# Twelve half gate tiles and seventeen top-k rounds placed at other steps of a sample attention loop

### What is the reference?

```python
h_in = h @ w_in                      # q, k, v of three branches, indexer columns, gate logits (3 x 1024)
o_sb  = stick_breaking_attention(q_sb, ks_sb, vs_sb, pos, k_pos)      # 6 heads x 64, cumulative products
o_fox = forgetting_attention(q_fox, ks_fox, vs_fox, g_q, g_all, pos, k_pos)   # softmax with a decay bias
# DSA: scores of the indexer choose TOPK = 528 // 4 = 132 keys of every row
isc = sum_h relu(q_idx @ k_idx) * w_idx
vals, idx = lax.top_k(isc, 132)
o_dsa = softmax(q_dsa @ k_sel * scale) @ v_sel
y = einsum('btnc,ncd->btnd', stack(o_sb, o_fox, o_dsa), w_branch)
merged = sum(sigmoid(gate_logit) * y, axis=branch)      # gate_logit: b, t, 3, 1024
out = merged @ w_out
```

### What does the change do?

It alters two tables and nothing else: `GATE_UNIT` says in which step each half of tiles 18 to 23 is computed (step 18 stands for the place after the loop), `ROUND_S` how many top-k rounds follow in which step. The halves stay twelve and the rounds seventeen.

```diff
-GATE_UNIT = {u: (18 + i // 2, i % 2) for i, u in enumerate((0, 1, 2, 4, 5, 7, 9, 11, 13, 15, 17, 18))}
+GATE_UNIT = {u: (18 + i // 2, i % 2) for i, u in enumerate((1, 3, 5, 7, 9, 10, 12, 13, 15, 16, 17, 18))}
 ROUND_P = {0: 2, 2: 3, 3: 3}
-ROUND_S = {0: 1, 1: 2, 2: 2, 3: 1, 4: 2, 5: 2, 6: 1, 7: 2, 8: 2, 9: 2}
+ROUND_S = {0: 1, 1: 2, 2: 1, 3: 2, 4: 1, 5: 2, 6: 1, 7: 2, 8: 2, 9: 3}
```

### What does the profiler show before the change?

One profiled execution on the slowest core, in us unless ns is written; L12 is line 12 of the kernel. 1 busy time (PEld: TensorE's weight loads), 2 busy tenths in 40 slices (PEclk: granted clock), 3 DMA queues, 4 the chain that ended last, 5 costly groups with the idle time before them and its releaser, 6 DMA issues.

```text
span 2462.0 us, 41376 instructions
## 1 busy us (share of the span) xinstructions
PE 2378.9 (97%) x17120; PEld 2049.1 (83%) x17120; DVE 1213.7 (49%) x2576; ACT 565.4 (23%) x1304; POOL 154.6 (6%) x292
## 2 busy tenths in 40 slices
PE   7999999999999999999999999999999899999998
PEld 6999996885666589999989999878656565999998
DVE  3566432533665425565255663335265844366742
ACT  3000022114544322001130000211235431410011
POOL 0000000000037100000000000000000560000000
PEclk8999999999999999999999999999999999999999
DMA  8355233762379442442424543448424993323232
GB/s 319 105 185 182 95 128 134 240 221 95 116 258 313 152 150 103 172 165 94 136 103 172 184 138 108 145 149 260 164 93 158 295 299 118 112 73 134 95 116 73
DMA packets 299915, 390.84 MB, mean 159 GB/s; under 512 B 33773, under 2 KB 245609, under 8 KB 299730
## 3 DMA queue, kind: packets, MB, share of 16 engines
q1 hardware_dynamic: 275746, 333.91, 40.6%
q0 software_dynamic: 16896, 45.43, 5.6%
q10 hardware_dynamic: 7088, 8.87, 1.0%
HBM read 378.54 MB, written 9.62 MB: 158 GB/s over the span
## 4 chain that ended last, share of the span: by engine, by line
PE 86%; DMA 5%; ACT 3%; DVE 2%; SPq 1%; POOL 1%; issue 1%; ACTq 0%; DVEq 0%; POOLq 0%
PE PS L719 28%; PE PS L766 12%; PE PS L972 6%; PE PS L1209 4%; PE PS L920 4%; PE PS L866 3%; PE PS L702 3%; PE PS L646 3%; PE PS L686 2%; DMA QKT<-cache_fox_k 2%; PE PS L822 2%; PE PS L942 2%; PE PS L814 2%; PE PS L1231 2%; PE PS L1223 2%
## 5 line engine op out<-in xcount | busy, mean ns | idle before, releaser
L719 PE MATMUL PS<-OT,RING 128*128 128x192 f32 x1216 | 222.5, 326 | 0.0
L719 PE MATMUL PS<-H,RING 128*128 128x192 f32 x1216 | 211.7, 327 | 0.0
L719 PE MATMUL PS<-OT,QR 128*128 128x192 f32 x1216 | 210.0, 326 | 0.0
L719 PEld LDWEIGHTS PS<-OT,RING 128*128 128x128 f32 x1216 | 201.8, 190 | 0.0
L719 PEld LDWEIGHTS PS<-H,RING 128*128 128x128 f32 x1216 | 198.0, 190 | 3.5 <-issue 3.2
L719 PEld LDWEIGHTS PS<-OT,QR 128*128 128x128 f32 x1216 | 199.7, 190 | 0.0
L972 PE MATMUL PS<-H,RING 128*128 128x384 f32 x480 | 160.9, 490 | 0.0
L1337 ACT ACTIVATE QR<-QR 128x384 f32<-128x384 f32 x76 | 39.8, 524 | 509.2 <-DVE QR L1905 509.2
L972 PEld LDWEIGHTS PS<-H,RING 128*128 128x128 f32 x480 | 89.1, 190 | 61.4 <-issue 4.7
L1684 POOL DMA_DIRECT2D QR<-cache_sb_v x16 | 12.9, 805 | 1737.2 <-DVE QR L2233 1661.4
L719 PE MATMUL PS<-H,QR 128*128 128x192 f32 x608 | 111.2, 326 | 0.0
(11 more groups left out here) (309 smaller groups left out, 4238.8 us busy)
## 6 DMA issues: line engine op xcount, KB each, us to landing
RING<-ffn_w_in SPq DMA_DIRECT2D x80, 1024.0 KB, 7.2
RING<-w_in SPq DMA_DIRECT2D x64, 768.0 KB, 6.3
QR<-w_ada SPq DMA_DIRECT2D x34, 1024.0 KB, 9.7
BIG<-w_ada SPq DMA_DIRECT2D x34, 1024.0 KB, 10.5
RING<-ffn_w_out SPq DMA_DIRECT2D x32, 768.0 KB, 4.6
RING<-ffn_w_out SPq DMA_DIRECT2D x32, 640.0 KB, 5.3
QR<-cache_sb_v POOLq DMA_DIRECT2D x16, 768.0 KB, 6.5
QKT<-cache_sb_k SPq DMA_DIRECT2D x16, 768.0 KB, 4.7
```

Source lines behind the costliest of these rows:

```text
L719: mm = pe.matmul(PS[:, bank, GROUP[g]], a[:, k, :], x[:, k, :], start=(k == 0), stop=(k == 3))
```

### What were the times without the change?

| | |
|---|---|
| median of 3 runs (lowest to highest) | 2464.46 us (2463.84 to 2467.98) |
| profiled execution, its span | 2463.8 us, 2462.0 us |
| PE busy | 2378.9 us (97%) |
| DVE busy | 1213.7 us (49%) |
| ACT (ScalarE) busy | 565.4 us (23%) |
| mean granted TensorE clock | 0.993 of full speed |

### What was predicted before the run?

It took PE as nearly full and DVE's rounds as equally binding early; per layer -1.7 + 5.5 - 0.9 + 1.75 = up to +4.7 us, taken as +3.2 (+6.5 in two), giving 2471 us, between 2461 and 2478 us.

### What happened to the run time?

The kernel needs nearly the same time, 0.38% more.

| | before | after |
|---|---|---|
| median (lowest to highest) of 8 runs | 2465.56 us (2462.6 to 2468.41) | 2474.85 us (2467.85 to 2476.17) |
| ratio, 95% interval | | 1.0038 [1.0029, 1.0047] |
| span of the profiled execution | 2462.0 us | 2471.7 us |

The change made the kernel 9.3 us slower. The page of the changed kernel shows the same work in a longer span; PE's busy time differs by 0.3 us.

What follows compares the result with a forecast made beforehand.

Steps and rivals of the forecast that it cites:

- The early saving: Steps 0 to 5 of the sample loop: with DVE's rounds as bound, the loop is 1.7 us ahead at step 6, not 5.5.
- this lead is kept: From step 6 on: the 1.7 us gained early enters the layer's sum in full, as -1.7 us.
- The third round in step 9: Step 9, nearly full of DVE work: one more top-k round adds up to 1.75 us a layer and makes the mask later.
- The two halves added late: Steps after 9: two more half tiles cost their 5.5 us a layer, of which 0.9 us comes back.
- hidden waits: Halves hide 0.46 us waits for turned probabilities in steps 10, 12, 16 and uncover one in step 11: 0.9 us back.
- the wait of 1.23 us in step 12 stays: Step 12: this wait stands ahead of the place of the added half, so the half does not hide it.
- the likeliest side: Whole kernel: slower by over 0.2%, chance 0.58, against 0.28 for within 0.2% and 0.14 for faster by over 0.2%.
- The strongest other side: Late halves give bias and cache loads time, late waits vanish, DVE isn't binding early: near 2458 us; faster by over 0.2%: 0.14.

### Why the forecast came near the time, and which of its steps failed

**The main cause.** Taking gate matmuls out of steps 0 to 8 of the sample loop saved nothing there, and the same matmuls cost time in the later steps. The change takes 5.5 us of matmuls and one top-k round a layer out of steps 0 to 8, and these became 0.37 and 1.84 us longer in the two layers. Up to step 6 the top-k rounds on DVE leave PE a lead of only 1.57 and 0.72 us. In step 6 PE needs the keys of a cache whose load is queued behind 1.5 MB of gate weights. In layer 0 this load landed 49.05 us after the start of the loop before and 51.04 us after it in the changed kernel: the wait grew from 1.69 to 5.24 us (a second one of 1.63 us in step 8 went), and the matmuls behind it ran at the lower clock (eight turns in 1.97 us, not 1.09 us). With the weights issued four steps later the key load took 12.2 us in place of 18.56 us, the stall was gone, and steps 0 to 8 took 63.70 us in place of 70.10 us. With three quarters of three early halves left out altogether, 12.4 us of matmuls over both layers, the kernel took 2464.99 us, 0.9995 [0.9985, 1.0006] of the kernel before; there the waits for DVE, not the key load, took the gain.

The steps behind lose the rest: steps 9 to 11, with one round more, grew by 1.33 and 2.20 us, and those from step 12 on, with two halves more, by 1.10 and 1.70 us. With only the halves moved and the rounds left where they were, the kernel took 2473.75 us, ratio 1.0035 [1.0022, 1.0047], of the 1.0038 of the whole change.

**The early saving, forecast as 1.7 us a layer at step 6.** That size was right for the start of step 6 in layer 0 (1.57 us; 0.72 us in layer 1). The step that failed is the next one, that this lead is kept. It treated DVE's rounds as the only bound of the early steps and gave the cache loads, and the lower clock behind a wait, no term. That DVE's rounds are a bound was right: with three early halves thinned and the rounds kept, PE waited 2.04 us for DVE in steps 3 and 5, and step 6 started later than before. With the same halves thinned and all ten rounds of steps 0 to 5 left out, step 6 started 4.1 us earlier than in the kernel before and its key wait was 7.53 us; that kernel took 2463.5 us, ratio 0.9994 [0.9984, 1.0004]. So DVE is the first bound of the stick-breaking steps, and a key load behind the gate weights is the one right behind it. It is no fixed end of these steps: with the rounds alone moved, PE came to step 6 at 47.84 us, the load had landed, and steps 0 to 8 were 2.38 and 3.82 us shorter than before. In place of -1.7 us stand +0.37 and +1.84 us.

**The third round in step 9, forecast as up to 1.75 us a layer.** Right in its mechanism; the size was within the bound in layer 0 and above it in layer 1. Steps 9 to 11 hold two halves in both kernels and one round more, and grew by 1.33 and 2.20 us; PE's wait for DVE in step 10 is 1.33 us. With the rounds alone moved the kernel took 2467.59 us, ratio 1.0015 [1.0006, 1.0025], and these steps grew by 2.75 and 2.50 us.

**The two halves added late, forecast as 5.5 us less 0.9 us of hidden waits.** Too large for the changed kernel. From step 12 to the end the loop grew by 1.10 and 1.70 us. The forecast counted only the waits of 0.46 us as hidden and said that the wait of 1.23 us in step 12 stays; it fell to 0.66 us in layer 0 and rose from 0.92 to 1.29 us in layer 1, and the waits of 1.58 and 0.67 us in step 15 are gone. DVE's waits of over 1 us for the mask bias (the top-k mask, read back from memory) fell from 8.6 and 9.4 us over the loop to 2.6 and 4.4 us: the longer steps give this read time. Three late halves thinned gave back about 3.9 us for 12.4 us of matmuls, a third of their length, as those waits came back (8.8 and 9.9 us). The price isn't the same in every setting: with the halves alone moved, this stretch grew by 4.50 and 3.61 us, near the forecast of 4.6 us, as step 12 waited 2.40 and 1.98 us and then ran slowly.

**The sum.** The forecast was 2471 us, with +3.2 us a layer, and slower as the likeliest side. The loop grew by 2.80 and 5.74 us, 4.3 us a layer, and the rest of the 9.7 us between the two profiled spans lies outside the loops: 1.2 us, in code that the change doesn't touch. Ahead of the first loop alone the kernels of this case differ by up to 2.7 us, so it is taken for the spread of single executions. The time lay within the range, but partly since two misses offset each other: the early steps were 2.1 to 3.5 us worse than forecast, the late halves 2.9 to 3.5 us better than their 4.6 us. That the total came near is luck in this part.

**The strongest other side**, that the added late halves give the loads time and the kernel gets faster, was half true: the late waits did shrink, but for step 12 of layer 1. It failed because DVE was binding early, the key load took the lead that was left, and the added halves still cost more than the waits that they hid.

**What stays open.** The key load of step 6 was issued at the same distance from the loop's start in both kernels (32.5 us) and took 18.56 us in place of 16.6 us. While it was under way the DMA engines were full in both (share 1.06). In the changed kernel the next value load and the next key load were issued 1.56 us sooner after the loop's start, so more was in flight beside it; that this made the 2 us was not tried. The sizes of single stretches come from one execution of each kernel, and the lower clock sets in behind a wait in one execution and not in another; the two layers of the changed kernel differ by 2.3 us in their loops and those of the kernel with early halves thinned by 4.5 us. The times and ratios over all runs are firmer. It was not tried whether fewer bytes, and not another order of the loads, shorten the loop.

### What carries over to other kernels?

Before moving filler work between stages, look which bound lies behind the one that shows: here PE looked full, its early waits were for DVE, and a load on full DMA engines stood behind both. Filler that runs while another engine or a load would be waited for can be free, as taking it out leaves the wait; a cheap trial is to leave the filler out where it is and see whether any time goes. A weight load put off to ease a stall only helps if the DMA engines have room later; here it moved the stall from 5.24 us in step 6 to 7.99 us in step 10.

### What did the runs show of the hardware that was not expected?

A wait between busy stretches can cost more than itself. After the stall of 5.24 us the granted clock of 741 to 746 us was 0.52, and turns and value products went at about the 1.2 GHz level of TensorE's two (8 turns in 1.97 us); after the shorter waits of 1.63 and 0.46 us in step 8 of the kernel before it was 0.53 in 754 to 761 us. Step 1 of layer 1 in the changed kernel, behind waits of 0.71 and 2.44 us, took 9.18 us where the same step in layer 0, behind the same waits, took 7.57 us (granted clock 0.81 and 1.00): the same idle time is followed by the lower clock in one place and not in the other.

The landing time of a 768 KB load went from 4.2 us, when issued between 700 and 712 us, to 18.56 us for one issued at 722.50 us behind 1.5 MB of weights and beside value and bias transfers. With the weights issued later it was 12.2 us, at the same share of the DMA engines (1.05 while the load was under way, 1.06 with the weights ahead). A median over the loop (4.9 us for the loads of the FOX keys in the changed kernel, 9.8 us in the kernel before) hides the one load that PE waits for.
